# Long convolutions of an encoder layer: the odd transform is accumulated onto the even one, and the tail of the convolutions is reordered

## The edit

1. The odd half of a piece is accumulated onto the even half in the same bank, by TensorE. It can start only when ScalarE has copied the even half. The copy is scaled by 2, and VectorE's fold is one subtraction, 2 even - (even + odd), into the other bank. Piece 0, which is transformed at the end of the stage before, keeps its two instructions.
2. TensorE's pieces are issued in halves: the odd half of a piece stands behind the even half of the piece after it, where there is one.
3. The own back transform of the first half of the channels moves from behind piece 15 to between pieces 13 and 14, and its gating on VectorE from behind piece 15 to between them too; `normalise` stands behind piece 14, and `weigh` inside piece 15, between `imaginary` and `real`, the two parts into which `multiply` is cut.
4. The own back transform of the second half is done behind the first two products of the output projection (before: ahead of all), and in two parts: the terms that need piece 14 first, and those of piece 15 behind a wait of their own. Its banks change.
5. Six of the fillers go: three ahead of the norm's statistics, three behind its transposes.

```diff
-def transform_half(pe, out, dft, z_tok, c, j, par):
+def transform_half(pe, out, dft, z_tok, c, j, par, first=True):
...
-                           z_tok[:, 2 * par + x, c * UNIT:(c + 1) * UNIT], start=x == 0, stop=x == 1)
+                           z_tok[:, 2 * par + x, c * UNIT:(c + 1) * UNIT], start=first and part == 0 and x == 0,
+                           stop=x == 1, skip_group_check=True)
...
-    STEPS += [("piece", 12), ("piece", 13), ("piece", 14), ("piece", 15), ("own", 0)]
+    STEPS += [("piece", 12), ("piece", 13), ("own", 0), ("piece", 14), ("piece", 15)]
...
-    def piece(self, pe, m):
+    def half_piece(self, pe, m, par):
+
         c, j = self.PIECES[m % self.NP]
...
+        if par == 0:
+            if m >= self.NP:
+
+                pe.wait_ge(self.gated, 4 * (c + 1))
+        else:
+
+            pe.wait_ge(self.even_kept, m + 1)
+        transform_half(pe, self.banks("piece", m)[:, 0:2, :], self.dft, self.z_tok, c, j, par, first=par == 0
+                       ).then_inc(self.u_ready if par else self.even_ready, 1)
+
+    def tensor(self, pe, own_back):
...
+        for step, (kind, i) in enumerate(self.STEPS):
+            if step == 0:
+                continue
+            if kind == "piece":
+                self.bank_free(pe, step)
+                self.half_piece(pe, i, 0)
+            if last is not None:
+                self.half_piece(pe, last, 1)
+            last = i if kind == "piece" else None
+            if kind != "piece":
+                self.bank_free(pe, step)
+                (self.back if kind == "back" else own_back)(pe, i)
+        self.half_piece(pe, last, 1)
...
     def keep_even(self, act, m):
-        act.wait_ge(self.u_ready, m + 1)
+        act.wait_ge(self.even_ready, m + 1)
...
+        act.activation(self.even[:, m % 2, :, :], self.banks("piece", m)[:, 0:2, :], ACT.Copy,
+                       scale=1.0 if m == 0 else 2.0).then_inc(self.even_kept, 1)
...
         dve.wait_ge(self.even_kept, m + 1)
-        dve.tensor_tensor(plus, even, minus, ALU.add)
-        dve.tensor_tensor(minus, even, minus, ALU.subtract).then_inc(self.folded, 1)
+        dve.wait_ge(self.u_ready, m + 1)
...
+            dve.tensor_tensor(minus, even, plus, ALU.subtract).then_inc(self.folded, 1)
...
-    BACK_BANKS = (0, 4)
+    BACK_BANKS = (4, 6)
...
-        pe.wait_ge(self.convs.y_ready, LongConvs.NP + 4 * c + 4)
-        for f in range(4):
+        pe.wait_ge(self.convs.y_ready, LongConvs.NP + 4 * c + 3)
+        for f in (0, 2, 1, 3):
+            if f == 1:
+                pe.wait_ge(self.convs.y_ready, LongConvs.NP + 4 * c + 4)
...
-        keep_clock(pe, self.acc[:, 4, :], self.consts["ones"], 8)
+        keep_clock(pe, self.acc[:, 4, :], self.consts["ones"], 5)
         self.norm.of_rows(pe)
...
-        keep_clock(pe, self.acc[:, 4, :], self.consts["ones"], 5)
+        keep_clock(pe, self.acc[:, 4, :], self.consts["ones"], 2)
...
             mixing.turn(pe, 0)
+            for k in range(2):
+                mixing.product(pe, k)
             mixing.back(pe, 1)
-            for k in range(3):
-                mixing.product(pe, k)
+            mixing.product(pe, 2)
             mixing.turn(pe, 1)
...
             mixing.gate(dve, link, 0)
+            convs.multiply(dve, 14)
+            mixing.normalise(dve, link, 0)
+            convs.imaginary(dve, 15)
+            mixing.weigh(dve, 0)
+            convs.real(dve, 15)
             dve.wait_ge(convs.y_ready, 2 * LongConvs.NP - 1)
             convs.combine(dve, 2 * LongConvs.NP - 1)
-            mixing.normalise(dve, link, 0)
-            mixing.weigh(dve, 0)
             mixing.gate(dve, link, 1)
```

37 lines of the change are left out of this document (19 added, 18 removed).

## The program it belongs to

```python
def fft_long_conv(u, kf, d):                    # u: (B, L, C)
    uf = jnp.fft.rfft(u, n=2 * L, axis=1)
    y = jnp.fft.irfft(uf * kf[None], n=2 * L, axis=1)[:, :L]
    return y + u * d

def hyena(hy, conv_w, conv_b, kf, hy_bias):     # z = x2 * (h2 * (x1 * (h1 * v)))
    v, x1, x2 = jnp.split(short_conv(hy, conv_w, conv_b), 3, axis=-1)
    z = v
    for o, gate in enumerate((x1, x2)):
        z = gate * fft_long_conv(z, kf[:, o], hy_bias[o])
    return z
...
mix = group_rms_norm(jnp.concatenate([attn, hyena(...)], -1), mix_norm_g)
h = layer_norm(alpha * h + mix @ w_out, ln1_g, ln1_b)
h = layer_norm(alpha * h + peer(h, ...), ln2_g, ln2_b)   # peer picks rows of U and V by top-k scores
```

## Where the time went without the edit

| | |
|---|---|
| device time, three runs | 987.39 us median (986.99, 987.39, 1002.63) |
| the profiled execution | 985.43 us, span 983.9 us on core 1, the slowest; the other cores 970.3 to 983.3 us |
| TensorE, VectorE, ScalarE, GpSimd busy | 56%, 68%, 27%, 23% of the span |
| the convolutions and the projection behind them on core 1 | about 431 us to 543 us |
| the first gather of an expert is issued | 568.81 us |

### One profiled run, no edit

How to read it: one execution, slowest core, us unless ns; L and a number is a source line. 1 busy time by engine, 2 the same in 40 slices (tenths; PEclk the granted TensorE clock), 3 DMA queues, 4 the chain that set the end, 5 groups by cost and what they waited for, 6 DMA issues and landing times.

```text
span 983.9 us, 9803 instructions; the slowest of 8 cores (970.3 to 983.9 us)
## 1 busy us (share of the span) xinstructions
PE 548.1 (56%) x2836; PEld 432.5 (44%) x2836; DVE 671.7 (68%) x964; ACT 262.3 (27%) x491; POOL 230.1 (23%) x180
## 2 busy tenths in 40 slices
PE   4788869999999998999996970000000000000004
PEld 3577658888777776788872750000000000000001
DVE  4889844655545546649784455897798779977866
ACT  1677634433433435420000221210011001100000
POOL 2355540000000000017561011351114111415410
PEclk9999999999999999999997995555555555555556
DMA  8646358554445336559459779999999999999994
GB/s 208 161 140 181 125 157 234 176 170 153 141 135 170 102 113 180 163 171 352 162 172 334 272 248 335 335 345 338 345 347 337 345 338 344 333 350 345 343 341 156
DMA packets 40969, 238.55 MB, mean 242 GB/s; under 512 B 5449, under 2 KB 10889, under 8 KB 28628
## 3 DMA queue, kind: packets, MB, share of 16 engines
q0 software_dynamic: 9968, 134.22, 39.6%
q1 hardware_dynamic: 30948, 103.70, 33.3%
HBM read 227.95 MB, written 9.96 MB: 242 GB/s over the span
## 4 chain that ended last, share of the span: by engine, by line
DMA 32%; PE 13%; DVE 6%; issue 4%; ACT 0%; DVEq 0%; POOL 0%; POOLq 0%; ACTq 0%
DMA expert_pair_work<-peer_uv,picks 15%; DMA expert_pair_w_out<-peer_uv,picks 7%; DMA expert_pair_x<-peer_uv,picks 6%; PE banks L767 4%; DMA expert_pair_v<-peer_uv,picks 3%; PE banks L1333 3%; DVE expert_sums L1994 3%; PE banks L1515 1%; PE banks L1688 1%; PE banks L272 0%; DVE products L1361 0%; PE banks L2029 0%; PE banks L2024 0%; PE banks L1611 0%; PE banks L1439 0%
## 5 line engine op out<-in xcount | busy, mean ns | idle before, releaser
L272 PE MATMUL banks<-ones_sb 128*128 128x128 f32 x122 | 17.8, 308 | 325.0 <-DVE expert_sums L1994 323.3
L272 PEld LDWEIGHTS banks<-ones_sb 128*128 128x128 f32 x122 | 16.7, 220 | 328.0 <-issue 328.0
L147 DVE TENSOR_TENSOR in_w_split<-raw_weights,in_w_split 128x1024 fp32r<-128x1024 f32 x86 | 101.8, 1222 | 39.8 <-ACT in_w_split L141 39.6
L323 PE MATMUL banks<-h0T_split,in_w_split 128*128 128x512 f32 (+1 forms) x320 | 121.4, 379 | 11.1 <-DVE in_w_split L147 9.3
L325 PE MATMUL banks<-h0T_split,in_w_split 128*128 128x512 f32 (+1 forms) x320 | 120.8, 378 | 0.0
L324 PE MATMUL banks<-h0T_split,in_w_split 128*128 128x512 f32 (+1 forms) x320 | 120.8, 377 | 0.0
L141 ACT ACTIVATE in_w_split<-raw_weights 128x1024 fp32r<-128x1024 f32 x88 | 89.2, 1053 | 38.1 <-DMA raw_weights<-w_in 31.8
L1380 POOL TENSOR_TENSOR products<-products,imaginary_part 128x512 f32<-128x512 f32 x15 | 19.1, 1272 | 317.1 <-DVE products L1361 317.1
L1944 DVE SCALAR_TENSOR_TENSOR expert_pair_work<-expert_pair_work,h 128x2048 f32<-128x2048 f32 x27 | 61.9, 2291 | 36.2 <-DMA expert_pair_work<-peer_uv,picks 36.2
L1968 ACT ACTIVATE expert_weights<-expert_dots 128x1 f32<-128x1 f32 x60 | 12.2, 203 | 273.2 <-DVE expert_pair_work L1944 126.8
L323 PEld LDWEIGHTS banks<-h0T_split,in_w_split 128*128 128x128 f32 x320 | 61.1, 191 | 24.4 <-issue 13.8
(11 more groups left out here) (304 smaller groups left out, 1197.6 us busy)
## 6 DMA issues: line engine op xcount, KB each, us to landing
raw_weights<-w_in SPq DMA_DIRECT2D x88, 512.0 KB, 5.1
spectra<-spectrum_piece SPq DMA_DIRECT2D x16, 512.0 KB, 3.3
filter_spectrum<-spectra SPq DMA_DIRECT2D x16, 512.0 KB, 6.0
h<-x SPq DMA_DIRECT2D x4, 1024.0 KB, 13.8
w_out_rows<-w_out SPq DMA_DIRECT2D x4, 1024.0 KB, 12.1
wq_in_Y<-peer_wq SPq DMA_DIRECT2D x4, 1024.0 KB, 10.5
wq_in_w_out<-peer_wq SPq DMA_DIRECT2D x4, 1024.0 KB, 16.3
w_pairs<-f_w SPq DMA_DIRECT2D x8, 256.0 KB, 7.6
```

The lines of the kernel that those rows point to most:

```text
L147: engine.tensor_tensor(self.part(i, 1), self.raw[:, i % RAW, :], self.part(i, 0).bitcast(F32), ALU.subtract).then_inc(self.lo_ready[i % 2], 1)
L272: pe.matmul(bank[:, 0:P], ones[:, :], ones[:, :], start=True, stop=True)
L323: pe.matmul(out, hi, xs[:, 0, k, 0:cols], start=k == 0, stop=False)
```

## On the chip

New time over old: 0.9922, so faster.

The changed kernel takes 979.42 us at the median of five runs (978.49 to 981.53), the kernel before 987.39 in the same comparison. The ratio, which leaves out runs in which one die (cores 0 to 3, or 4 to 7) had a lower clock than the other, is 0.9922 with a 95% interval of 0.9900 to 0.9944, so the change is worth some 0.6 to 1.0%, well inside the 2% called no change. The profiled executions took 980.99 us and 985.43, 4.4 apart.

What follows compares the result with a forecast made beforehand. The prediction took TensorE to bound the stretch to 501 us and VectorE that to 524; 4.2 us to the last product plus 1.2 from fillers gave 5.4 us saved, so 982 us, range 977 to 988.

Steps and rivals of the forecast that it cites:

- the rival in which the clock stays up: TensorE's tail: the clock does not fall in the gaps, 1.9 us more saved, 7.3 us in all, 980; chance 0.17.
- Fold: VectorE's pieces 12 to 15: one instruction less, 4.07 us each instead of 4.68, together 2.4 us shorter.
- The odd half's wait: TensorE's pieces: ScalarE's copy is covered by other half pieces except once, at piece 5; 0.3 us charged.
- The rival of the slipping plan: Ahead of VectorE's tail: TensorE loses 0.1 us at each of 25 half pieces, 2.5 us go, 984 to 986; chance 0.20.
- the exposed copy: Rival, TensorE's pieces: 0.85 us wait for ScalarE ahead of each of 13 odd halves, 11 us, 993; chance 0.06.
- Interleaving, piece 14's margin, weighing: VectorE's tail: piece 12 begins 1.35 us later, piece 14 has 0.2 us margin, weighing ends at 519.6 instead of 525.4.
- The clock: TensorE's tail: two gaps drop the clock, some 3.7 us of work run at half, costing 1.9 us; two products take 5.5.
- the 4.2 us to the last product: TensorE's tail: the last product ends at 538.7 us instead of 542.92, a saving of 4.2 us.
- The order of products and own back transform: Behind the weighing: 3.6 us of products run while VectorE works; the third product (1.8 us) hides behind the second own back transform.
- Fillers: Around the norm: six fillers less save 0.7 us ahead of it and 0.5 us behind its transposes, together 1.2 us.
- Weight loads and the end: SyncE's loads end by 563 us, nothing charged; 2 us more saving would be clipped; the tail's saving counts in full.
- a core which starts earlier ends earlier: Behind the first gather: a core that starts earlier ends earlier by at least as much, read from cores 0 and 1.

Runs made afterwards that it cites:

- e3: Kernel before with only the accumulation on TensorE, interleaved halves and one-instruction fold; tail order, banks and fillers as before: 980.60 us, ratio 0.9986.
- e12: Changed kernel without interleaving, each odd half right behind its own even half, full clock in the pieces: 995.17 us (one run).
- e9: Changed kernel with 7 and 8 idle-time matmuls added in TensorE's two tail gaps, full clock in the pieces: 978.55 us, ratio 0.9922.
- e11: Changed kernel with the second own back transform again ahead of the first three products, full clock in the pieces: 981.20 us (one run).
- e2: Changed kernel with the six dropped fillers put back (8 ahead of the norm's statistics, 5 behind its transposes): 978.70 us, ratio 0.9946.
- e8: Changed kernel once more, unchanged, beside the kernel before on a chip with a lower granted clock: 995.10 us, ratio 0.9944.
- e4: Changed kernel with accumulation and interleaving taken back (two-instruction fold); tail order, split wait, banks and fillers stay changed: 979.75 us, ratio 0.9994.
- e10: Changed kernel with 15 one-column memsets added on VectorE ahead of the stage's first fold: 979.43 us (one run).
- e5: Changed kernel with 7 and 8 idle-time matmuls added in TensorE's two tail gaps, on the lower-clock chip: 993.21 us, ratio 0.9914.
- e7: Changed kernel without interleaving, each odd half right behind its own even half, on the lower-clock chip: 1003.18 us (one run).

## Afterwards

### Why the prediction was right, and where it was not

The forecast was 982.0 us, 5.4 below the median before; 979.42 came out. That is inside the range of 977 to 988, but below the 980.5 to 984 that the forecast itself was given, and next to the 980 of the rival in which the clock stays up, which did not happen: that closeness is chance. The mechanism gave 4.65 us by the distances, 0.75 less than forecast, while the medians gave 2.6 more. The steps, in their order:

- **Fold.** 4.07 us a piece, as predicted; e3 gives 1.04 us at the weighing where 2.4 - 1.35 = 1.1 was the term. Right.
- **The odd half's wait.** 0.3 us were charged. The first five pieces take 17.72 to 17.89 us on the eight cores where the earlier trace rows have 17.50, so 0.2 to 0.4; on core 1 the chain has the wait where it was expected, at the copy of piece 5. Right. The rival of the slipping plan, 0.1 us at each of 25 half pieces, did not come, nor did the exposed copy. The Trainium skill (Perfetto Trace Analysis, Matmuls) says that independent groups of products should rotate through different PSUM banks, so that reading one out overlaps the next. The trace agrees: without the other half piece between the halves e12 pays 0.89 us at each of 15 pieces, with it the view of waits lists none. By the Trainium skill (TensorE: Matmul & The Clock Gate, The cost: per-tile semaphore tail), which puts an increment at 26.3 ns, the sum would have been an estimated 0.4 us smaller. The trace does not show that: two pieces take 6.91 us after and 6.91 before.
- **Interleaving, piece 14's margin, weighing.** Piece 12's fold 1.28 us later behind the first fold (1.35 predicted); piece 14 without a wait; the weighing ends at 519.79 + 0.48, less the 0.57 by which the stage began later, 519.7 (519.6 predicted); the last combination at 523.7 (523.6). Right.
- **The clock.** That it falls was right, and the rival "the clock stays up" wrong. The term was mis-sized: the step said that two products take 5.5 us, a cost of 1.9. They take 6.2 to 6.6 on seven cores, and e9 measures what the fall costs at the aggregation: 2.60. With the 0.57 us taken off, the second own back transform on core 1 ended at 528.3 us and the last product at 539.95, where 527.1 and 538.7 were predicted. I had let the work at half clock end by a duration borrowed from another stage; when the clock comes back is a fact of its own (about 523.5 us on core 0, after 526 on core 1). The 0.7 us between 1.9 and 2.6 are what is missing from the 4.2 us to the last product: 3.53.
- **The order of products and own back transform** carried the term that the products run while VectorE works: 1.85 us of it by e11, with the clock down in both. Right.
- **Fillers.** 1.2 us predicted, 0.77 measured (e2). Eight to five gave 0.90 - 0.36 = 0.54 instead of 0.7; five to two was put at 0.5, with a wait for four gains counted in; that wait ended 1.35 us behind the first gain's start (546.78 - 545.43, core 1) instead of 1.16, and 0.23 is left of this step.
- **A gain that no step had:** 0.35 us at the key scores' maximum, in each run with the one-instruction fold; its cause is open. So 5.4 - 0.7 - 0.4 + 0.35 = 4.65: two errors in one direction and one, by luck, in the other.
- **Weight loads and the end.** They end later and cost nothing: from the first gather to the end 412.6 us against 412.9. They end later than the 563 us predicted (on core 1 the DMA share is still 0.97 from 563 to 565), and the clipping of a further 2 us of saving did not come: e9 saves 2.6 more, and from its first gather to the end it is 412.7. That a core which starts earlier ends earlier was read from two cores and is no rule: before, core 3 issued its first gather 1.8 us behind core 1 (570.58) and ended 0.6 us ahead of it (983.3 against 983.9). The conclusion holds at the mean.
- **Medians.** 8.0 us in the first comparison is more than any step has; e8 gave 4.2. That the result lies 2.6 us under the forecast is not explained by any step that was measured.

### What to carry to other kernels

When work is moved so that an engine starts earlier but in pieces, price the gaps that this opens on TensorE, and look at the granted clock in them first: here two gaps of 1.86 and 2.23 us ate 2.6 of the 7.3 us, a single one of 1.12 ate nothing (e12), and idle-time matmuls that fit the waits gave the 2.6 back. Size such fillers by records in a trace of the same filler, since one that outlasts the wait becomes the wait. An accumulation that waits for another engine's copy was nearly free here with independent work between the halves (0.2 to 0.4 us, once) and cost 13.4 us without, so the order and the accumulation are one change and not two.

### What the hardware showed beyond expectation

- VectorE's stream has a pause of 0.35 us at one place in some kernels (the key scores' maximum before and in e4), and one of the same length elsewhere when 15 instructions are added ahead (piece 2's first product in e10). The Trainium skill (Advanced Engine Details and Errata, ISA Cache) says that an engine's instruction cache has two lines of 256 instructions each; no run here shows whether the pause is one of its line changes.
- On the chip of e5 to e8 the same unbroken line of TensorE was granted less: window of core 1 of e8, against the same stretch of e7, where TensorE stops at each copy.

```profile
490.00:510.00 20.00, 20.00 (x81) 17.06 (x80) 10.80 (x19) 1.65 (x3) 11.05 (x9) 0.85 0.25 81
```

```profile
490.00:510.00 20.00, 17.32 (x76) 14.23 (x75) 11.93 (x18) 1.79 (x3) 7.52 (x6) 0.96 0.16 53
```

With TensorE busy all the time the clock is 0.85 at the mean, with pauses 0.96; from 440 to 460 us, over all cores, it is 0.81 to 0.82 in e8 and 0.92 to 1.00 in e7. The exposed copies cost 7.9 us at the weighing there (106.73 against 98.85) and 13.6 where the clock was 1.00 either way. So on the chip that granted less, part of the waits came back as clock; this rests on one execution of each.
